# A fourth expert's down weights fetched ahead into the second norm's parameter rows, and these rows fetched behind that group

**Trace summary.** One profiled execution on the slowest core, in us unless ns is written; L12 is line 12 of the kernel. 1 busy time (PEld: TensorE's weight loads), 2 busy tenths in 40 slices (PEclk: granted clock), 3 DMA queues, 4 the chain that ended last, 5 costly groups with the idle time before them and its releaser, 6 DMA issues.

```text
span 1241.0 us, 19501 instructions
## 1 busy us (share of the span) xinstructions
PE 1068.5 (86%) x7694; PEld 647.8 (52%) x7694; DVE 415.0 (33%) x995; ACT 260.3 (21%) x622; POOL 78.7 (6%) x109
## 2 busy tenths in 40 slices
PE   8999998879897986677899999988799788886775
PEld 5784755353535454344688847554445353543442
DVE  3893623222413132221333327232233231322213
ACT  4381411111111111011132223211112111111110
POOL 3064000000000000000340000000000000000000
PEclk9999998989999999798999999999899899989888
DMA  9274799999999999999990545999999999999995
GB/s 346 71 285 190 288 403 413 422 421 412 420 421 421 421 420 420 421 420 416 345 338 35 207 200 237 372 420 421 421 401 421 422 420 422 421 420 421 420 420 212
DMA packets 83450, 447.62 MB, mean 361 GB/s; under 512 B 7822, under 2 KB 25293, under 8 KB 35740
## 3 DMA queue, kind: packets, MB, share of 16 engines
q1 hardware_dynamic: 80870, 439.25, 87.0%
q0 software_dynamic: 2064, 6.98, 1.6%
q10 hardware_dynamic: 422, 0.08, 0.0%
HBM read 445.20 MB, written 1.05 MB: 360 GB/s over the span
## 4 chain that ended last, share of the span: by engine, by line
PE 52%; DMA 39%; SPq 3%; DVE 2%; issue 2%; ACT 1%; POOL 0%; DVEq 0%
DMA ring<-in_l_exp_w_up 22%; DMA ring<-in_l_exp_w_down 15%; PE bank L1168 11%; PE bank L1326 7%; PE bank L1003 5%; PE bank L1361 4%; PE bank L931 4%; PE bank L1006 2%; PE bank L874 2%; DMA ring<-in_l_exp_w_gate 2%; PE bank L1074 2%; SPq L670 2%; PE bank L1131 2%; SPq L732 2%; PE bank L1295 1%
## 5 line engine op out<-in xcount | busy, mean ns | idle before, releaser
L1326 PE MATMUL bank<-ring,big 128*32 128x256 f32 x2816 | 186.2, 425 | 66.6 <-DMA ring<-in_l_exp_w_up 40.8
L1326 PEld LDWEIGHTS bank<-ring,big 128*32 128x32 f32 x2816 | 113.0, 122 | 135.9 <-issue 102.5
L1168 PE MATMUL bank<-ring,big 128*64 128x512 f32 x608 | 149.6, 626 | 23.7 <-DMA ring<-in_l_exp_w_up 23.7
L1168 PEld LDWEIGHTS bank<-ring,big 128*64 128x64 f32 x608 | 49.1, 144 | 114.1 <-issue 113.3
L1361 PE MATMUL bank<-ring,big 128*32 128x512 f32 (+1 forms) x736 | 89.6, 629 | 20.3 <-DMA ring<-in_l_exp_w_down 18.4
L1623 ACT ACTIVATE ys_high<-bank,gcol 128x512 fp32r<-128x512 f32 (+1 forms) x86 | 58.3, 678 | 160.1 <-PE bank L1361 102.8
L2216 DVE TENSOR_TENSOR mixT<-mixT,bank 128x512 f32<-128x512 f32 x120 | 79.9, 685 | 27.1 <-PE bank L1295 17.9
L2186 DVE TENSOR_TENSOR big<-big,bank 128x256 f32<-128x256 f32 x22 | 9.3, 421 | 222.4 <-PE bank L1326 222.4
L1206 PE MATMUL bank<-pick,xs_high 128*128 128x128 f32 x352 | 83.1, 279 | 0.0
L1206 PE MATMUL bank<-pick,xs_low 128*128 128x128 f32 x352 | 81.4, 275 | 0.0
L2351 POOL TENSOR_TENSOR rstd<-rstd,half 128x1 f32<-128x1 f32 x10 | 10.5, 1046 | 1087.2 <-DVE rstd L1726 1087.1
(11 more groups left out here) (308 smaller groups left out, 1422.1 us busy)
## 6 DMA issues: line engine op xcount, KB each, us to landing
ring<-in_l_exp_w_gate SPq DMA_DIRECT2D x122, 1024.0 KB, 13.4
ring<-in_l_exp_w_up SPq DMA_DIRECT2D x122, 1024.0 KB, 17.8
ring<-in_l_exp_w_down SPq DMA_DIRECT2D x114, 1024.0 KB, 17.7
ring<-in_l_w_in SPq DMA_DIRECT2D x13, 1024.0 KB, 12.2
ring<-in_l_w_out SPq DMA_DIRECT2D x8, 1024.0 KB, 8.5
lead_par<-in_l_exp_w_down SPq DMA_DIRECT2D x4, 1024.0 KB, 11.7
ring<-in_l_exp_w_gate SPq DMA_DIRECT2D x8, 512.0 KB, 9.2
ring<-in_l_exp_w_up SPq DMA_DIRECT2D x8, 512.0 KB, 10.8
```

The source lines that it names most:

```text
L1168: ins = mm(ps[SLOTS * q:SLOTS * q + SLOTS, :], xg[:, c, SLOTS * j:SLOTS * j + SLOTS], both[:, c, 0:n:n - 1], start=(c == 0), stop=(c == C ...
L1326: ins = mm(ps[r, 0:HID], xn[:, c, r], loop_weights(L, j, w)[:, c, :], start=(c == 0), stop=(c == C - 1))
```

**Starting point.**

- median of 3 runs: 1240.75 us (1239.65 to 1242.38)
- the profiled execution, span: 1241.0 us
- PE busy: 1068.5 us, 86%
- DVE, ACT, POOL busy: 415.0, 260.3, 78.7 us
- moved by DMA: 447.62 MB, 361 GB/s over the span
- of it SP's queue q1: 439.25 MB, 87.0% of 16 engines' span
- POOL's queue q0: 6.98 MB, 1.6%
- chain that ended last: PE 52%, DMA 39%, SP's queue 3%, DVE 2%

**Reference program.**

```
mix = mixer(x)                       # layer 0: convolution + latent attention; layer 1: forgetting attention
x = LN(alpha*x + mix;   ln1_g, ln1_b)
x = LN(alpha*x + moe(x); ln2_g, ln2_b)
moe(x) = sum over the 6 of 64 experts that the router takes: gate * ((silu(x@wg) * (x@wu)) @ wd)   + a shared expert
```

**Modification.** The lead has a fourth weight, (0,2) of turn0, and so all four downs of turn0. It goes into rows 4 and 5 of `par`. SP issues it in layer 0 behind the in-projection's weights, in layer 1 behind its twelve in-projection loads and a wait for the end of layer 0's second norm, which reads these rows. The other three are issued where they were. The freed slot (0,2) is refilled for back1 together with the three others. ln2_g and ln2_b are no longer fetched in POOL's old places, but in a new function `last_norm`: POOL waits until turn0's bank ("dn", 0, 1) is complete, by which (0,2) has been read, issues the two fetches and goes on to the second norm's two powers.

```diff
-LEAD = [(1, 2), (2, 2), (3, 2)]
+LEAD = [(1, 2), (2, 2), (3, 2), (0, 2)]
...
-        lead_par = over("lead_par", "par", 0, [P, 2 * UNIT], F32)
+        lead_par = over("lead_par", "par", 0, [P, 3 * UNIT], F32)
...
                         load(("in1", k), by_chunk(unit(("in1", k))), win[:, :, 256 * k:256 * k + 256])
+                def load_lead(j, w):
+
+                    sp.dma_start(loop_weights(L, j, w, LED), expert_weights(L, GE + j, w)).then_inc(S("lead_full"), 16)
+
+                if L:
+                    sp.wait_ge(S("ln_done"), 4)
+                load_lead(*LEAD[3])
                 wout = I[f"l{L}_w_out"].rearrange("(k j p) n -> k p j n", p=P, j=2)
...
                 sp.wait_ge(S("ln_done"), 4 * L + 2)
-                for j, w in LEAD[1:]:
+                for j, w in LEAD[1:3]:
                     load_lead(j, w)
...
             pool.wait_ge(S("conv_pool"), TAPS)
-            for k, name in ((3, "ln2_g"), (4, "ln2_b")):
-                params(0, k, name)
+
+            def last_norm(L):
+
+                ExpertLoop(L, "turn0", banks, S, bank, i=0).read(pool, ("dn", 0, 1))
+                for k, name in ((3, "ln2_g"), (4, "ln2_b")):
+                    params(L, k, name)
+                for tb in range(TB):
+                    power(rstd[:, tb:tb + 1])
 
             for _ in range(2):
                 for tb in range(TB):
                     power(rstd[:, tb:tb + 1])
-            for tb in range(TB):
-                power(rstd[:, tb:tb + 1])
+            last_norm(0)
...
-            for k, name in enumerate(("b_out", "ln1_g", "ln1_b", "ln2_g", "ln2_b")):
+            for k, name in enumerate(("b_out", "ln1_g", "ln1_b")):
                 params(1, k, name)
...
             router(1)
-            for _ in range(2):
-                for tb in range(TB):
-                    power(rstd[:, tb:tb + 1])
+            for tb in range(TB):
+                power(rstd[:, tb:tb + 1])
+            last_norm(1)
```

More of the change, by code:

```diff
@@ L680, in in_place @@
                     return [sp.value_load(order[0:1, bass.ds(at + j, 1)], min_val=0, max_val=NE - 1) for j in range(GE)]
-                def load_lead(j, w):
-                    sp.dma_start(loop_weights(L, j, w, LED), expert_weights(L, GE + j, w)).then_inc(S("lead_full"), 16)
                 sp.wait_ge(S("ln_done"), 4 * L + 2)
-                for j, w in LEAD[1:]:
+                for j, w in LEAD[1:3]:
                     load_lead(j, w)
```

**Outcome.** New time over old: 1.0036, so close to no change.

The changed kernel takes 1246.39 us (median of 6 runs, 1244.80 to 1247.91), the kernel before, on the same chip, 1241.57 us (6 runs, 1239.55 to 1243.68). The ratio is 1.0036 [1.0025, 1.0047]: slower by 4.8 us. The forecast was 1246.0 us and slower. The profiled execution of the changed kernel took 1245.78 us, of which 1243.9 us are its span; so about 1.9 us of a time lie outside the span.

The account below looks back on a forecast made before the run. Full DMA engines (421 GB/s) bound both expert stretches, running empty only at turn1's releases; 1241.0 + 2 x 2.6 = 1246.2, by the median 1246.0 us, slower by 0.42%; range 1240.0 to 1249.0, the forecast's own 1243.5 to 1248.5.

Parts of the forecast that it names:

- Rows overtake the ups: After 247.58 us in layer 0, the rows' 1 MB on POOL's queue moves ahead of back1's last up weights.
- 2.6 us a layer: Price of the rows' 1.0486 MB at 406 GB/s, added to the wait for back1's ups in each layer.
- PE waits 20.2 us: Layer 0: PE was said to wait 20.2 us for back1's up weights, until 265.23 us.
- The saved megabyte is worth nothing: q1 carries 1 MB less behind back1's ups; the 2.5 us per layer are spent in the gap.
- The stream stands empty that much longer: Before turn1's first release in each layer, engines stay empty 2.6 us longer; the stream behind cannot win it back.
- the release at 294.57: Layer 0: first slot release from turn1's first half of matmuls, forecast to move to 297.2 us.
- The clock taken as 0: 64 matmuls after the ups' wait: up to 2.0 and 1.0 us more or 1.7 and 2.7 less; 0 taken.
- The absolute time: Whole kernel: span 1241.0 + 2 x 2.6 = 1246.2, less 0.25 to the median, gives 1246.0 us.
- A: Rival: overtaking costs nothing, as rows come late or queued transfers absorb PE's delay; about 1241 us, chance 0.17.
- B: Rival: the saved megabyte counts, the rows fall into empty time at the releases; 1236.0 us (1235.8 by median), chance 0.10.
- C: Rival: half clock through all 64 matmuls in both layers, 8.2 us more, 1249 us; chance 0.07.

Follow-up runs that it names:

- e1: The change, but POOL fetches the second norm's two rows behind back1's ups, not behind turn0's first downs: 1241.92 against 1241.32 us, ratio 1.0003.
- e3: The kernel before with only the rows' fetch moved behind turn0's first downs, three lead weights as before: 1245.44 against 1241.32 us, ratio 1.0039.
- e2: The change, but POOL fetches the rows behind the last group's ups: 1243.0 against 1241.32 us, ratio 1.0029.
- e7: The change, but SP fetches the rows on its own queue behind the last downs: 1242.72 against 1241.43 us, ratio 1.0004.
- e5: The change, but POOL fetches the rows behind the first half of turn1's gate and up matmuls: 1248.55 against 1241.43 us, ratio 1.0064.
- e9b: e7 with one of back1's four downs issued behind back1's gates and ups: 1237.12 against 1241.66 us, ratio 0.9967.
- e10b: e8 with back1's gates and ups issued pair by pair: 1234.96 against 1241.66 us, ratio 0.9950.
- e8: e7 with two of back1's four downs issued behind back1's gates and ups: 1238.38 against 1241.43 us, ratio 0.9975.

**Why the prediction was right.**

- **Rows overtake the ups: shown.** The first and last packets came as forecast (by 252 and 259 us; from 249, to 257), and the queues took turns by packets. e1 moves the rows behind the ups and the loss is gone, e3 does nothing but move the rows and has all of it.
- **2.6 us a layer: right for the wait.** The waits grew by 2.61 and 2.35 us, in e3 by 2.62 and 2.39. The sum, 5.2, was measured as 4.8 [3.1, 5.8]. By layer the loss was uneven, 3.3 and 1.8 us; the clock's +0.44 and -1.05 (below) go the same way and are as large as the difference.
- **"PE waits 20.2 us": misread.** That is the time from the issue of the ups to their landing. PE stood idle for 7.1 us of it before and for 9.7 after. The growth is the same, and so the sum was not touched.
- **The saved megabyte is worth nothing: shown** by e2, e3 and e7, three kernels with it, without it, and with it and no overtaking.
- **The stream stands empty that much longer: right in size, incomplete in place.** I had the release at 294.57 alone. A third to a half of the empty time lies some 11 us earlier, before turn1's downs, because PE, late by the same wait, frees those slots late too. The empty time grew by 3.8 us in the two layers together, 1.1 us less than the time lost; the windows don't resolve the rest.
- **The clock taken as 0: its size was covered by the bounds.** The 64 matmuls gave +0.44 and -1.05 us, within the +2.0 and -1.7, +1.0 and -2.7 written down. The net, -0.6, is smaller than the scatter of the start, which the prediction had not seen at all: 11.4 to 14.3 us for one projection. That PE's idle time before the ups would stay 6 us or longer did not hold in layer 1: it was 5.38 us.
- **The absolute time: partly luck.** I put a span (1241.0) beside a median of whole times (1240.75) and called the difference 0.25 us. A span lacks some 1.9 us of its execution's time, so that execution was slower than the median by some 2 us. It did not hurt, since the sum came down to the median plus 5.2. But the median before was itself 0.8 us higher in these runs, so the same sum would have given 1246.8: that 1246.0 lies 0.4 us from the result is in part chance.
- **The rivals.** A (nothing is lost) describes e1, where the packets do come later, and nothing is lost. B (the saved bytes count) is refuted for this change, and its own condition, rows at the empty place, made things worse in e5. It comes true only when the release moves too, in e9b and e10b. C (half clock throughout, 1249) did not occur: the 64 matmuls took 5.82 and 5.39 us, not 7.40.

**What to carry to other kernels.**

A transfer on a second queue is not free because it is small or late in need: it takes turns packet by packet with the first queue, and what it moves is added to whatever the compute engine is waiting for there, so issue it behind that wait or on the same queue at the back (e1, e7), and not ahead of the next such wait (e2). Bytes saved ahead of a place where the queue runs empty for want of a release are worth nothing, until the order of loads lets that release come sooner; then they count (0 us in e7, 6.7 us in e10b, with the same bytes). Look for each such place, since closing one opened another some 50 us earlier (e8).

**What the runs showed of the hardware.**

A fetch issued by POOL while the other queue was full moved its first packets 3.3 us or more after issue, and in e5, where the queue ran empty at the time of the issue, more than 3 us after; so it missed that empty place. The first projection, the same instructions in every kernel, took 11.37 to 14.34 us in the executions shown; a shift in a trace must be measured behind such a place, not from the span's start.
